# Layer 1 turns x into token order in its tiles 8 to 11, and five whole weight slots in x replace two in its leading columns

## The chip, the cores and the metric

One Trainium2 chip; the kernel runs on its 8 cores at once, each with its own columns of the sequence. The metric is the time of the slowest core in device microseconds: the median of three runs for the kernel before, and for one execution that was also profiled the span from the first to the last instruction beside it.

## What is computed

One inference step of a two-layer trunk. Every layer projects the normalised x with one wide matrix, feeds three mixers with the parts (attention in a window of 128 with learned sinks; pooling over windows of 2, 4, 8 and 16; a spatial gate over chunks of 128), and projects their gated outputs back:

```python
for l in range(DEPTH):                                    # 2
    h = rmsnorm(x, norm_pre[l])                           # D_MODEL 2048
    z = h @ w_in[l]                                       # 2048 x 5120
    q, k, v, g_att, xb, g_pool, u, vs, g_sgu = split(z)
    a = window_attention(rope(q), rope(k), v, sinks)      # 16 heads of 64, 4 for keys and values
    b = pool_mix(xb) * pool_scale                         # matmul by group with pool_w
    c = u * (tril(w_s) @ layernorm(vs) + b_s)             # 4 heads
    y = concat(a * silu(g_att), b * silu(g_pool), c * silu(g_sgu)) @ w_out[l]   # 2048 x 2048
    x = x + rmsnorm(y, norm_post[l])
```

This is done for 512 prompt positions and for 8 sequences of 4 sample positions with caches. The outputs are x of both kinds, the new keys, values and pooling rows, and the normalised v of the spatial gate. Everything is float32.

## The kernel before, in words

**Tiles and halves.** Each core has 64 prompt positions and one sample sequence of its own, and in layer 0 also the positions before them that its window needs: x is [128, 16, 324], features on partitions in 16 groups, 324 columns. A layer's weights are 56 tiles of 128 output columns (0 to 3 keys and values, 4 to 7 the spatial v, 8 to 15 queries, 16 to 19 pooling, 20 to 23 u, 24 to 39 gates, 40 to 55 the output projection). SP loads each tile in two halves of 512 KB; half m = 2 x tile + 0 or 1. All of layer 0's halves, and layer 1's from tile 8 on, are split: ScalarE writes the rounded upper part of a half (`w_hi`, L978), VectorE the rest (`w_lo`, L1268), and TensorE takes three products of them (layer 0: L873 to L878; layer 1: L852 to L854, in groups of four tiles with the tokens as rows). Layer 1's tiles 0 to 7 take the raw weights (L870).

**The raw ring.** In layer 0 a half lands in one of five slots `w`; in layer 1 in one of ten: those five, two in the leading 128 columns of x (strided, 512 B a run), one in `vn`, two behind what layer 1 needs of `mix`. Half m takes slot m % 5 or m % 10. `load_half` (L561 to L580, on SP) waits until the slot's last half was split or used; the two slots in `mix` wait for all of the new x (`x_ready`). Behind the raw slots stand the split ones, three in layer 0 and five in layer 1. SP issues everything in the order written: in layer 0 tile 4 is preceded by `load_turn` (cos, sin, ident), `load_tables` (masks, wmask, tri, inv, g_post) and `load_attention`, tile 6 by `load_pooling`, `load_spatial`, `load_norm` twice and `load_bias`. Before that, SP waits after the very first piece of weights until it has landed (`w_first`).

**Side work.** `side_plan` (L169 to L200) says after which tile and which group of 16 TensorE does a small job: scores, turns, values, pooling products (`pm`), the turn of v (`vt`), the turn of the sample probabilities (`spt`), the turn of x to token order (`xt`). Four side banks hold the results in a written order of turns; a job waits until ScalarE or VectorE has emptied the bank's last user. `xt` reads x and fills the bank in tiles 14, 16, 18 and 20 of layer 1, and ScalarE copies it to `x_tok`, which the end adds y to.

**Loops.** ScalarE and VectorE run a loop over m with the splits of the tiles one (layer 0) or two (layer 1) ahead, the stages of attention by their step, the windows of pooling, and the evacuation of finished tiles. Constants name the steps: `PM0` (pool products), `MASK_AT` (VectorE's masking of the spatial weights, L1402), `WIN_AT` (windows, L1388 to L1395). At the end y is added in four quarters of 512 columns, and SP stores each in two pieces.

Of the kernel before, what the change touches and what calls it, by code (L numbers as in the profile page):

```python
# [26 lines left out]
ALU = mybir.AluOpType  # L27
# [3 lines left out]
P = 128  # L31
# [42 lines left out]
RAW1, RAW2 = 5, 10  # L74
# [29 lines left out]
NTAB, NATT, NMIX, OUTS = 6, 4, 8, (8, 4)  # L104
# [62 lines left out]
def side_plan(l):  # L167
# [8 lines left out]
    for i in range((s + HB + 1) // 2):  # L176
        at(VS0 + 1, 1, ("vt", i))
# [71 lines left out]
def program(nc, xt, w_units, cos_t, sin_t, mask_t, smask_t, inv_t, wmask_t, tri_t, ident_t, g_pre_t, g_post_t, g_row,  # L249
            kc, vc, kc_rows, vc_rows, state_t, sink_t, ssink_t, pool_w, pscale_t, ln_g, ln_b, wt_t, wts_t, bs_t,  # L250
            y_out, k_out, v_out, pool_out, vn_out, nk_s, nv_s):
    with ExitStack() as ctx:
# [75 lines left out]
        with ExitStack() as second:  # L328
# [10 lines left out]
        w += [mix_flat[:, KT * NF[1] + i * HK * P:KT * NF[1] + (i + 1) * HK * P].rearrange("p (t c) -> p t c", c=P) for i in range(2)]  # L339
        sq_flat = sq[:, :, :].rearrange("p e n -> p (e n)")  # L340
# [11 lines left out]
        w_landed = [sem(f"w_landed{j}") for j in range(RAW2)]  # L352
        tab_in, rot_in, ident_in, g_in, att_in, mix_in, out_done, y_done = (sem(n) for n in (
            "tab_in", "rot_in", "ident_in", "g_in", "att_in", "mix_in", "out_done", "y_done"))
# [170 lines left out]
        def _(sp):  # L525
            def load_tables():
                for dst, src in ((mask[:, :, :], mask_t), (smask[:, :], smask_t), (wmask[:, :, :], wmask_t), (tri[:, :], tri_t),
# [34 lines left out]
            def load_half(l, n, hf):  # L562
# [7 lines left out]
                elif slot >= RAW2 - 2:  # L570
# [3 lines left out]
                if (l, n, hf) == (0, 0, 0):  # L574
# [3 lines left out]
                    sp.wait_ge(w_first, 16)  # L578
# [26 lines left out]
            for l in range(DEPTH):  # L605

                late = (RAW1 + 1) // 2
                for n in range(NB):
                    if l == 0 and n == VS0:
                        load_turn()  # L610
                        load_tables()
                        load_attention(0)
                    if l == 0 and n == VS0 + 2:
                        load_pooling(0)
                        load_spatial(0)
                        load_norm(0, 0)
                        load_norm(0, 1)
# [40 lines left out]
            for i, q in enumerate((3, 0, 1, 2)):  # L658
# [1131 lines left out]
```

## Time and profile before

| | us |
|---|---|
| median of 3 runs | 575.02 (573.54 to 575.29) |
| the profiled execution, its own time | 575.01 |
| its span on the slowest core (core 0) | 573.2 |
| spans of the eight cores | 555.8 to 573.2 |
| busy on core 0: TensorE, VectorE, ScalarE | 530.9, 415.4, 370.4 |
| moved by DMA on core 0 | 127.48 MB, 222 GB/s over the span |

Busy time of TensorE (PE) is modelled, since matmuls overlap; PEld is the load of its weights. A row of a timeline has start, duration, line, operation and tiles, and in brackets the idle time before it with what ended it. A row of the chain has start, duration and what the end of the kernel hung on there; DMA stands for the time from a transfer's issue to its landing. SPq is SP's queue.

### The profile page before, as it was taken

The numbers are of one execution on the slowest core, as the hardware profiler recorded it, in microseconds if no ns is written. First come the engines' busy times: TensorE is split into PE (matmuls) and PEld (weight loads), VectorE is DVE, ScalarE is ACT, GpSimd is POOL, SyncE is SP. The second block draws the span as 40 slices with busy tenths as digits, with TensorE's granted clock in tenths as the row PEclk, the third lists the DMA queues.
The fourth block names the chain that finished last, engine by engine and source line by source line (L and its number), as shares of the span: only waits on it lengthen the run. The fifth ranks groups of instructions, "written<-read, shape, count | busy, mean of one in ns | idle before, by whom it ended". The sixth has DMA issues, their size and how long they took to land.

```text
span 573.2 us, 9157 instructions; the slowest of 8 cores (555.8 to 573.2 us)
## 1 busy us (share of the span) xinstructions
PE 530.9 (93%) x3290; PEld 448.1 (78%) x3290; DVE 415.4 (72%) x783; ACT 370.4 (65%) x686; POOL 0.5 (0%) x8
## 2 busy tenths in 40 slices
PE   7899899999899999999999999996798799998974
PEld 7898899988788899999999999973465366664542
DVE  1885768878878767777666658446899985796665
ACT  2773778877856765666655537546768876685752
POOL 0000000000000000000000000000000000000000
PEclk9999899999979999999999999999989988998998
DMA  7999789974554589798989765999999997999982
GB/s 148 293 293 219 199 220 215 208 208 148 148 148 128 145 175 260 193 244 217 220 221 248 184 178 133 269 255 261 301 301 288 295 303 212 240 257 284 336 229 73
DMA packets 62892, 127.48 MB, mean 222 GB/s; under 512 B 8404, under 2 KB 34532, under 8 KB 62780
## 3 DMA queue, kind: packets, MB, share of 16 engines
q1 hardware_dynamic: 62704, 126.89, 82.5%
q8 instruction: 26, 0.43, 0.3%
q14 instruction: 18, 0.15, 0.1%
q10 hardware_dynamic: 144, 0.02, 0.0%
HBM read 125.63 MB, written 1.77 MB: 222 GB/s over the span
## 4 chain that ended last, share of the span: by engine, by line
PE 57%; DMA 17%; DVE 11%; ACT 7%; issue 4%; SPq 2%; DVEq 0%; ACTq 0%
PE z L873 24%; PE z L878 11%; DMA w<-in_w_units 8%; DVE w_lo L1268 6%; PE z L870 6%; DMA mix<-in_w_units 5%; DMA vn<-in_w_units 5%; ACT w_hi L978 4%; PE z L852 3%; PE z L854 3%; PE z L853 3%; PE side L676 1%; SPq L545 1%; PE side L758 1%; DVE zz L1323 1%
## 5 line engine op out<-in xcount | busy, mean ns | idle before, releaser
L1268 DVE TENSOR_TENSOR w_lo<-w,w_hi 128x1024 fp32r<-128x1024 f32 (+1 forms) x159 | 192.6, 1219 | 74.2 <-ACT w_hi L978 71.9
L978 ACT ACTIVATE w_hi<-w 128x1024 fp32r<-128x1024 f32 (+1 forms) x159 | 166.5, 1051 | 59.2 <-PE z L878 25.5
L878 PE MATMUL z<-hs,w_lo 128*128 128x196 f32 (+3 forms) x768 | 202.5, 264 | 0.0
L873 PE MATMUL z<-hs,w_hi 128*128 128x392 f32 (+1 forms) x640 | 198.2, 373 | 0.0
L878 PEld LDWEIGHTS z<-hs,w_lo 128*128 128x128 f32 x768 | 149.0, 194 | 0.0
L873 PEld LDWEIGHTS z<-hs,w_hi 128*128 128x128 f32 x640 | 121.2, 189 | 5.8 <-issue 5.3
L852 PE MATMUL z<-w_hi,h 128*68 128x512 f32 (+1 forms) x128 | 54.0, 422 | 6.1 <-DVE w_lo L1268 4.0
L853 PE MATMUL z<-w_lo,h 128*68 128x512 f32 (+1 forms) x128 | 51.8, 405 | 0.0
L854 PE MATMUL z<-w_hi,h 128*68 128x512 f32 (+1 forms) x128 | 51.8, 405 | 0.0
L876 PE MATMUL z<-hs,w_hi 128*128 128x324 f32 (+1 forms) x128 | 40.2, 314 | 7.9 <-DVE w_lo L1266 3.0
L988 ACT ACTIVATE zl<-z 128x196 f32<-128x196 f32 (+1 forms) x48 | 16.0, 332 | 37.4 <-PE z L878 37.4
L877 PE MATMUL z<-hs,w_hi 128*128 128x324 f32 (+1 forms) x128 | 39.5, 309 | 0.0
L873 PE MATMUL z<-mix_late,w_hi 128*128 128x392 f32 x128 | 38.2, 362 | 0.0
L852 PEld LDWEIGHTS z<-w_hi,h 128*68 128x68 f32 (+1 forms) x128 | 18.6, 145 | 20.8 <-DVE w_lo L1268 6.2
L852 PE MATMUL z<-w_hi,mix 128*68 128x512 f32 x64 | 26.3, 411 | 6.8 <-DVE w_lo L1268 4.0
L876 PEld LDWEIGHTS z<-hs,w_hi 128*128 128x128 f32 x128 | 25.5, 199 | 8.9 <-DVE w_lo L1266 3.2
L878 PE MATMUL z<-mix_late,w_lo 128*128 128x196 f32 x128 | 32.3, 252 | 0.0
L1268 DVE TENSOR_TENSOR w_lo<-x,w_hi 128x1024 fp32r<-128x1024 f32 x19 | 23.1, 1221 | 11.3 <-ACT w_hi L978 11.3
L978 ACT ACTIVATE w_hi<-x 128x1024 fp32r<-128x1024 f32 x19 | 20.1, 1056 | 15.3 <-DMA x<-in_w_units 14.3
L978 ACT ACTIVATE w_hi<-mix 128x1024 fp32r<-128x1024 f32 x20 | 20.8, 1056 | 13.5 <-PE z L854 6.8
L1268 DVE TENSOR_TENSOR w_lo<-mix,w_hi 128x1024 fp32r<-128x1024 f32 x20 | 24.1, 1219 | 6.0 <-ACT w_hi L978 6.0
L854 PEld LDWEIGHTS z<-w_hi,h 128*68 128x68 f32 (+1 forms) x128 | 18.5, 145 | 12.4 <-issue 1.3
(203 smaller groups left out, 777.8 us busy)
## 6 DMA issues: line engine op xcount, KB each, us to landing
w<-in_w_units SPq DMA_DIRECT2D x168, 512.0 KB, 7.7
x<-in_w_units SPq DMA_DIRECT2D x22, 512.0 KB, 13.8
mix<-in_w_units SPq DMA_DIRECT2D x22, 512.0 KB, 8.7
vn<-in_w_units SPq DMA_DIRECT2D x11, 512.0 KB, 10.9
x<-in_xt SPq DMA_DIRECT2D x7, 324.0 KB, 9.9
w<-in_w_units SPq DMA_DIRECT2D x2, 256.0 KB, 6.8
poolw<-in_pool_w SPq DMA_DIRECT2D x2, 256.0 KB
lnp<-in_ln_g SPq DMA_DIRECT2D x2, 256.0 KB
```

What stands on the lines that cost most here:

```text
L545: sp.dma_start(dst, src).then_inc(mix_in, 16)
L852: pe.matmul(o, hi, w_h, start=(k == 0), stop=False)
L853: pe.matmul(o, hi, w_l, start=False, stop=False)
L854: mm = pe.matmul(o, lo, w_h, start=False, stop=(k == KT - 1))
L870: return pe.matmul(out, w[LANDS[(l, n, hf)][0]][:, j, :], rhs(None), start=(i == 0), stop=(i == KT - 1))
L873: pe.matmul(out, hi, rhs(None), start=(i == 0), stop=False)
L876: pe.matmul(out, hi, rhs(0), start=(i == 0), stop=False)
L877: pe.matmul(out, hi, rhs(1), start=False, stop=False)
L878: return pe.matmul(out, lo, rhs(0), start=False, stop=(i == KT - 1))
L978: act.activation(w_hi[WHERE[(l, n, hf)]][:, c:HK, :], w[slot][:, c:HK, :], ACT.Copy).then_inc(w_hi_ready, 1)
L988: act.activation(zl[:, n % 2, 0:c], Z[n % NZ][:, c:2 * c], ACT.Copy).then_inc(lo_ready, 1)
L1268: dve.tensor_tensor(w_lo[WHERE[at]][:, c:HK, :], w[LANDS[at][0]][:, c:HK, :], w_hi[WHERE[at]][:, c:HK, :].bitcast(F32), ALU.subtract).then ...
```

## The change

The first 32 halves of layer 1 follow a written list of slots 0 to 9, in which the two in x's leading columns come only at the start; from half 32 on (tile 16) a cycle of 13 slots has five new ones, whole rows of 4 KB a partition over all of x. For that `xt` moves to tiles 8 to 11, and SP waits for its four turns and the last split of a leading-column slot before half 32. The tables of layer 0, except cos, sin and ident, are loaded before tiles 7 to 19. The wait for `w_first` goes. Some steps move: `spt` of layer 0 and with it `spv` one tile later, `vt` of layer 0 one tile later, the pool products of layer 1 into tiles 28 and 29, the masking in layer 0 from step 7 to 20, the preparation of the sinks to step 15. At the end SP stores three pieces of y and ScalarE's queue two.

```diff
-RAW1, RAW2 = 5, 10
+RAW1, RAW2, RAW3 = 5, 10, 15
+RAW_FIRST = (0, 1, 2, 3, 4, 5, 6, 7, 0, 1, 2, 3, 8, 9, 4, 5, 6, 7, 0, 1, 2, 3, 8, 9, 4, 7, 0, 1, 2, 3, 8, 9)
+RAW_TURN = (10, 11, 12, 13, 14, 4, 7, 0, 1, 2, 3, 8, 9)
-A0, S0, PM0 = (16, 20), (16, 22), (24, 26)
-WIN_AT, MASK_AT, BN_AT, STD_AT, LN_AT = ((19, 1), (21, 2)), 7, (16, 12), (20, 15), ((23, 1), (25, 2))
+A0, S0, SPT_AT, PM0 = (16, 20), (16, 22), (23, 28), (24, 28)
+WIN_AT, MASK_AT, BN_AT, STD_AT, LN_AT = ((19, 1), (21, 2)), (20, 7), (16, 12), (20, 15), ((23, 1), (25, 2))
-NTAB, NATT, NMIX, OUTS = 6, 4, 8, (8, 4)
+NMASK, NTAB, NATT, NMIX, OUTS = 2, 4, 4, 8, (8, 4)
+SINK_AT, VT_AT = (15, VS0), (VS0 + 2, VS0 + 1)
...
-        at(VS0 + 1, 1, ("vt", i))
+        at(VT_AT[l], 1, ("vt", i))
-    at(s0 + 6, 2, ("spt", 0))
-    at(s0 + 7, 2, ("spv", 0))
+    at(SPT_AT[l], 2, ("spt", 0))
+    at(SPT_AT[l] + 1, 2, ("spv", 0))
-        at(PM0[l] + g, 10, ("pm", g))
+        at(*((PM0[0] + g, 10), (PM0[1] + g // 2, 2 + 8 * (g % 2)))[l], ("pm", g))
-            at(14 + 2 * q, 8, ("xt", q))
+            at(Q0 + q, 8, ("xt", q))
+def raw_slot(l, m):
+    if l == 0:
+        return m % RAW1
+    return RAW_FIRST[m] if m < len(RAW_FIRST) else RAW_TURN[(m - len(RAW_FIRST)) % len(RAW_TURN)]
-        _slot = _m % (RAW1, RAW2)[_l]
+        _slot = raw_slot(_l, _m)
+        x_flat = x[:, :, :].rearrange("p t n -> p (t n)")
+        w += [x_flat[:, i * HK * P:(i + 1) * HK * P].rearrange("p (t c) -> p t c", c=P) for i in range(RAW3 - RAW2)]
...
-                elif slot >= RAW2 - 2:
+                elif RAW2 - 2 <= slot < RAW2:
                     sp.wait_ge(x_ready, KT)
-                    sp.wait_ge(w_first, 16)
...
                     if l == 0 and n == VS0:
                         load_turn()
+                    if l == 0 and n == VS0 + 3:
+                        load_masks()
+                    if l == 0 and n == VS0 + 5:
+                        load_attention(0)
+                    if l == 0 and n == VS0 + 7:
+                        load_pooling(0)
+                    if l == 0 and n == XB0 - 2:
                         load_tables()
-                        load_attention(0)
-                    if l == 0 and n == VS0 + 2:
-                        load_pooling(0)
+                    if l == 0 and n == XB0:
                         load_spatial(0)
-                        load_norm(0, 0)
-                        load_norm(0, 1)
+                    if l == 0 and XB0 + 1 <= n <= XB0 + 2:
+                        load_norm(0, n - XB0 - 1)
+                    if l == 0 and n == XB0 + 3:
                         load_bias(0)
+                    if l == DEPTH - 1 and 2 * n == len(RAW_FIRST):
+                        for q in range(4):
+                            b, turn = SIDE[(l, "xt", q)]
+                            sp.wait_ge(side_full[b], turn + 1)
+                        low_ready(sp, (l,) + divmod(max(m for m, v in enumerate(RAW_FIRST) if v in (5, 6)), 2))
...
-            for i, q in enumerate((3, 0, 1, 2)):
+            for i, q in ((0, 3), (1, 0), (3, 2)):
                 sp.wait_ge(x_ready_v, i + 1)
-                for r0, r1 in ((0, CB), (CB, NF[1])):
-                    sp.dma_start(y_out[r0:r1, q * 4 * P:(q + 1) * 4 * P], x_tok[r0:r1, q * 4 * P:(q + 1) * 4 * P]).then_inc(y_done, 16)
+                c = slice(q * 4 * P, (q + 1) * 4 * P)
+                sp.dma_start(y_out[0:CB, c], x_tok[0:CB, c]).then_inc(y_done, 16)
...
+                    act.wait_ge(x_ready_v, 3)
+                    act.dma_start(y_out[0:CB, 4 * P:8 * P], x_tok[0:CB, 4 * P:8 * P]).then_inc(y_done, 16)
+                    act.wait_ge(x_ready_v, 4)
+                    act.dma_start(y_out[CB:nf, :], x_tok[CB:nf, :]).then_inc(y_done, 16)
...
+                    dve.wait_ge(tab_in, 16 * NTAB)
                     dve.wait_ge(mix_in, 16 * NMIX * (l + 1))
...
-                    if m == MASK_AT:
+                    if m == MASK_AT[l]:
                         for hh in range(4):
                             mask_weights(hh)
```

## Rows read from the trace of the kernel before

**Rows 1.** The cores: span and mean granted clock of each.

```profile
core 0: 573.2 us, clock 0.973
core 1: 562.2 us, clock 0.985
core 2: 555.8 us, clock 0.987
```

**Rows 2.** Core 0: length; busy PE, PEld, DVE, ACT, POOL; PEclk, DMA share, GB/s.

```profile
42.50:73.30 30.80, 27.18 (x208) 26.60 (x209) 20.44 (x35) 16.96 (x32) 0.00 (x0) 0.94 0.84 217
73.30:118.50 45.20, 45.20 (x318) 44.03 (x316) 35.07 (x68) 37.85 (x71) 0.00 (x0) 1.00 0.94 212
118.50:180.30 61.80, 58.55 (x396) 49.94 (x398) 50.60 (x148) 43.20 (x116) 0.00 (x0) 0.94 0.52 153
180.30:338.20 157.90, 157.90 (x1095) 153.98 (x1096) 111.81 (x189) 95.84 (x174) 0.00 (x0) 1.00 0.81 202
338.20:381.30 43.10, 43.05 (x317) 42.69 (x317) 24.93 (x73) 22.25 (x62) 0.00 (x0) 1.00 0.81 222
381.30:412.90 31.60, 25.37 (x112) 13.74 (x110) 23.75 (x40) 21.48 (x26) 0.00 (x0) 1.00 0.95 279
412.90:485.00 72.10, 64.54 (x321) 39.18 (x322) 61.96 (x132) 53.34 (x100) 0.00 (x0) 0.91 0.92 279
485.00:564.70 79.70, 72.87 (x316) 42.47 (x314) 58.00 (x56) 52.23 (x62) 0.00 (x0) 0.98 0.93 256
```

**Rows 3.** The same of core 2, whose stages begin and end earlier.

```profile
41.90:70.60 28.70, 25.43 (x208) 25.04 (x209) 21.77 (x35) 18.60 (x33) 0.00 (x0) 1.00 0.82 245
70.60:115.80 45.20, 45.20 (x318) 44.03 (x316) 35.08 (x68) 37.87 (x71) 0.00 (x0) 1.00 0.88 217
...
377.20:400.90 23.70, 23.68 (x112) 14.36 (x110) 19.77 (x31) 16.68 (x19) 0.00 (x0) 1.00 1.01 299
400.90:469.30 68.40, 60.95 (x321) 36.58 (x322) 61.39 (x132) 54.20 (x100) 0.00 (x0) 0.98 0.97 298
469.30:545.60 76.30, 71.14 (x317) 42.10 (x315) 57.99 (x56) 52.45 (x62) 0.00 (x0) 1.00 0.92 266
```

**Rows 4.** The chain that ended last, in order of time: start, us, what.

```profile
1.21 6.75 DMA w<-in_w_units
...
9.30 8.06 DMA w<-in_w_units
...
36.13 4.37 SPq L545
...
42.95 14.54 DMA w<-in_w_units
...
377.70 13.94 DMA w<-in_w_units
...
541.34 13.69 DMA vn<-in_w_units
```

**Rows 5.** SP's own waits: us in total, times, longest.

```profile
SPq L580 <- DVE w_lo L1268: 356.1, 153, 11.0
```

**Rows 6.** Timeline of TensorE: start, us, line, operation, tiles, count.

```profile
155.92 0.52 PE L676 MATMUL side<-ident,ps 16*128 16x16 f32 x8 [1.80 <-ACT pt L1007]
...
343.64 13.51 PE L870 MATMUL z<-h,w 128*128 128x196 f32 x80
...
406.58 0.60 PE L676 MATMUL side<-ident,x 128*68 128x128 f32 x4
```

**Rows 7.** What touches the tile of spatial weights: VectorE's masking, ns min/median/max.

```profile
L1402 DVE TENSOR_TENSOR wt<-wt,wmask x8: 214/284/352, 69.8 to 383.9; 128x192 f32<-128x192 f32 x4, 128x64 f32<-128x64 f32 x4
```

**Rows 8.** Timeline of SP: start, us to issue them, line, transfers.

```profile
355.06 0.81 SPq L580 DMA_DIRECT2D mix<-in_w_units  x2
...
567.23 4.17 SPq L661 DMA_DIRECT2D out_y<-h  x8
```

**Rows 9.** Waits from 338 to 565 us: us in total, times, longest.

```profile
ACT w_hi L978 <- DMA x<-in_w_units: 14.3, 9, 5.5
ACT w_hi L978 <- DMA w<-in_w_units: 8.4, 15, 1.6
```

More of the change, by code:

```diff
@@ L351, in program @@
         w_first, hi_first, lo_first = sem("w_first"), sem("hi_first"), sem("lo_first")
-        w_landed = [sem(f"w_landed{j}") for j in range(RAW2)]
-        tab_in, rot_in, ident_in, g_in, att_in, mix_in, out_done, y_done = (sem(n) for n in (
-            "tab_in", "rot_in", "ident_in", "g_in", "att_in", "mix_in", "out_done", "y_done"))
+        w_landed = [sem(f"w_landed{j}") for j in range(RAW3)]
+        mask_in, tab_in, rot_in, ident_in, g_in, att_in, mix_in, out_done, y_done = (sem(n) for n in (
+            "mask_in", "tab_in", "rot_in", "ident_in", "g_in", "att_in", "mix_in", "out_done", "y_done"))
         set_up, kv_used, half_used, z_ready, z_free, evac_done = (sem(n) for n in (
@@ L525, in _, with load_masks @@
         def _(sp):
+            def load_masks():
+                for dst, src in ((mask[:, :, :], mask_t), (smask[:, :], smask_t)):
+                    sp.dma_start(dst, src).then_inc(mask_in, 16)
             def load_tables():
-                for dst, src in ((mask[:, :, :], mask_t), (smask[:, :], smask_t), (wmask[:, :, :], wmask_t), (tri[:, :], tri_t),
+                for dst, src in ((wmask[:, :, :], wmask_t), (tri[:, :], tri_t),
                                  (inv[:, :, :].rearrange("p g n -> p (g n)"), inv_t.rearrange("g n -> (g n)").partition_broadcast(P)),
@@ L1199, in _ @@
                         swap_halves(m - VS0 - 3)
-                    g = m - PM0[l]
-                    if 0 <= g < 4:
+                    for g in range(4):
+                        if m != PM0[l] + (g if l == 0 else g // 2):
+                            continue
                         act.wait_ge(mix_in, 16 * NMIX * (l + 1))
@@ L1205, in _ @@
                         side.freed(act.activation(mixes[l][:, 8 + g, 0:nf], side.bank("pm", g)[:, 0:nf], ACT.Copy, scale=pscale[:, g:g + 1]), "pm", g)
-                    q = (m - 15) / 2
-                    if l == DEPTH - 1 and q in range(4):
-                        q = int(q)
+                    q = m - Q0
+                    if l == DEPTH - 1 and 0 <= q < 4:
                         side.wait_full("xt", q)
@@ L1539, in _ @@
                     evacuate(n)
-                dve.wait_ge(att_in, 16 * NATT * (l + 1))
-                if l == 0:
-                    dve.wait_ge(tab_in, 16 * NTAB)
-                for e in range(2):
-                    for i in range(2):
-                        own.mark(dve.tensor_scalar(sink_h[i * HD:(i + 1) * HD, :, e], sink[e * HD:(e + 1) * HD, :, i], -1.0, None, ALU.mult))
-                own.mark(dve.tensor_scalar(ssink[:, :], ssink[:, :], -1.0, None, ALU.mult))
-                for m in range(VS0, STEPS[l]):
+                for m in range(VS0, STEPS[l]):
+                    if m == SINK_AT[l]:
+                        dve.wait_ge(att_in, 16 * NATT * (l + 1))
+                        for e in range(2):
+                            for i in range(2):
+                                own.mark(dve.tensor_scalar(sink_h[i * HD:(i + 1) * HD, :, e], sink[e * HD:(e + 1) * HD, :, i], -1.0, None, ALU.mult))
+                        own.mark(dve.tensor_scalar(ssink[:, :], ssink[:, :], -1.0, None, ALU.mult))
+                        own.settle()
+                        dve.wait_ge(mask_in, 16 * NMASK)
                     v = unit_at(l, m, (0, 0))
```

9 lines of the change are left out of this document (5 added, 4 removed).

## Prediction

> **What bounds the kernel now.** I read the cores first, then a table by stage of the slowest core and of the fastest, then the chain of waits, then the queue of SyncE (SP) and single waits where the chain names them. A tile is one of the 56 units of a layer, a half one of its two 512 KB weight loads; half m belongs to tile m/2.
>
> Core 0 sets the time (573.2 us) and core 2 is 17 us ahead [rows 1]. In three stages of core 0 TensorE is hardly ever idle: 73.3 to 118.5 (45.2, the same on core 2), 180.3 to 338.2 (157.9, none idle) and the first eight tiles of layer 1 (43.05 of 43.10). Those are TensorE's own, and nothing that only speeds up transfers shortens them [rows 2, 3]. The gap comes from other stages. From 42.5 to 73.3 TensorE is busy 27.2 of 30.8 at a granted share of 0.94 of the clock; core 2 does it in 28.7, with 25.4 busy at full clock. Tiles 8 to 15 of layer 1 take 31.6 against 23.7, tiles 16 to 31 72.1 against 68.4 (VectorE busy 62.0 and 61.4: that stage is VectorE's), tiles 32 to 55 79.7 against 76.3, where TensorE's own work on core 2 is 71.1 [rows 2, 3]. The chain says what the losses hang on: three transfers in the first 58 us, the third of 14.5 us right behind SP's table loads, and in layer 1 transfers of 13.9 and 13.7 us [rows 4]. From half 23 (issued 377.70, landed 391.64) to half 107 (landed 555.03) it is 84 halves in 163.4 us, 1.945 us a half, ring stalls included [rows 4]. So layer 0 is TensorE's, apart from the start, the table burst and one stall in the attention; layer 1 changes between transfers, VectorE and TensorE.
>
> **The change, part by part** (times of core 0).
>
> *Start.* SP no longer waits for the first piece of weights (issued 1.21, landed 7.96), so half 1's loads go out 5.4 us sooner (2.6 for 8.0). The chain's last wait on a landing is half 2's, at 17.36 [rows 4]; after that the engines feed each other. Ahead of half 2's end stand 2.3 MB, of which about 0.5 have landed at 7.96; the rest at 279 GB/s [rows 2] needs 6.4 us, so 14.4 instead of 17.4. Split and sum of the tiles in between must keep up, so I take -2 of the 3. Bounds: -5.4, and +0.9 should the first 256 KB share the engines with what follows.
>
> *The table burst.* All 2.7 MB of tables (from the shapes in the code) but cos, sin and ident leave the gap between halves 7 and 13. Half 12 took 14.54 us instead of the 8.06 of half 2 [rows 4]. With halves 8 to 13 loaded in time the stage falls to TensorE's work, 25.4 at full clock [rows 3]: -5.4 on core 0, -3.3 on core 2. The first turns of v moving one tile back are the same work. Bounds -3.3 and -5.5 (27.2 busy less the 1.8 that 0.06 of the clock costs over 30.8 us).
>
> *The tables' new place.* Eighteen issues now stand between the weight loads of tiles 7 to 19. SP spends most of its time waiting for a raw slot (356 us in 153 waits [rows 5]), so their issue time (4.37 us at worst, for a small one behind a full queue [rows 4]) is mostly hidden; their bytes are not. SP runs three or four tiles ahead, so they fall mostly into 73.3 to 118.5, where TensorE is never idle at 212 GB/s [rows 2]; layer 1 shows 279 at the same DMA share, so there is room for 67 GB/s x 45.2 us = 3.0 MB against 2.7 MB. That says 0. The other end: the old burst cost 6.5 us for 1.6 MB, 4 us a MB, so 10.9 for all if nothing is hidden. Nearer the first, since five raw and three split halves stand ahead of TensorE: +3. VectorE's new waits on the tables (windows from tile 19, mask at tile 20) have the splits queued behind them, and TensorE waits for those; the last table is issued some three tiles (5 us each [rows 2]) before, so 0.
>
> *Attention of layer 0.* TensorE idles 1.80 us at 155.92, because the turn of the sample probabilities stands right behind one whose bank ScalarE frees late [rows 6]; the stage is granted 0.94 of the clock, so 7.4 us of it at the lower of the two levels (1.2 GHz), 3.7 us lost [rows 2]. The turn now comes one tile later. The masking of the weights (four of 0.35 us and a small one [rows 7]) comes into tile 20 on VectorE, which is busy 50.6 of 61.8 here. Bounds -5.5 (1.80 + 3.7) and +2 (the stall stays, the masking is added). I take -2.5.
>
> *Turn of layers.* Half 8 needed all of x written (issued 355.06 [rows 8]); it now takes slot 0 and needs TensorE's first 16 matmuls of the 80 that take 13.51 from 343.64, so 346.3 [rows 6]: 8.7 us sooner, then one half per 2.7 us as slots 0 to 3 come free. The next stage, tiles 8 to 15, then loses its waits and goes from 31.6 towards core 2's 23.7. The four turns of x move into it: 4 x 0.60 on TensorE [rows 6]. 23.7 + 2.4 = 26.1: -5.5. Bounds 0 and -7.9. The turns share a bank with the turns of v of the spatial mixer and ScalarE empties it behind two splits, so TensorE at half 19 needs half 23 landed: up to four halves (7.8 us) if transfers are late, nothing if half 8's 8.7 us hold; that is why 0 stays an end.
>
> *Tiles 16 to 31.* VectorE's work there is unchanged. Core 2 shows 68.4 for it; three x turns leave, while two of the four pool products now wait for ScalarE within two tiles. -3; bounds -6 and +2.
>
> *The ring.* From half 32 on thirteen slots instead of ten, all in whole 4 KB rows. Between halves 18 and 31 it has only eight. The waits put a price on the strided pair in x: ScalarE waited 14.3 us in 9 waits for halves there, 8.4 in 15 for those in w [rows 9], 1.59 against 0.56 each; two in ten halves make 0.2 us a half, and 1.945 becomes 1.74. At tile 32, thirteen halves stand ready; 35 and the last gain table (36 in all) take 62.6 us, and TensorE needs the last about 4 us before its 71.5 are over. So it isn't kept waiting: 79.7 to 71.5, -8.2. Bounds -3.4 (core 2's 76.3) and -8.6.
> The Trainium skill (DMA: Bandwidth & Descriptors, Specifications) puts the least run for line rate at 512 B, which is what the strided slots have; by it those slots lose nothing, 36 halves take 70 us, 2.5 more than there is, and the forecast would be 553.5 us; the waits per half say otherwise here.
>
> *End.* Eight issues of y on SP in 4.17 us [rows 8] become three there and two on ScalarE's queue: three issues of 0.5, -1.5; bounds 0 and -2. Nothing is queued behind ScalarE's two waits.
>
> Sum: -2 - 5.4 + 3 - 2.5 - 5.5 - 3 - 8.2 - 1.5 = -25.1, a span of 548.1. The execution read took 575.01 us for its span of 573.2 and is the median of the runs (575.02): +1.8, 549.9. Core 2 by the same steps (-2 - 3.3 + 3 - 2.5 + 2.4 - 5.2 - 1.5) comes to 546.7, so the cores draw together; for the slowest of eight I add 1: **551**.
>
> **The rivals.**
> *Transfers stay the pace of layer 1.* For it: DMA share 0.92 to 0.95 in all its later stages, and of the pair of cores 0 and 1 one is 11 us behind the other [rows 1, 2], as if what one gains the other loses. Against: tiles 16 to 31 take 68.4 on core 2, whose transfers are earlier, for 72.1 on core 0, so most of that stage does not follow them [rows 2, 3]. Then every landing comes earlier by layer 0's 6.9 and half 8's 8.7 and no more: 573.2 - 15.6 - 1.5 + 1.8 = 558.
> The Trainium skill (HBM Reference, Specifications) has two cores share a memory domain, some 358 GB/s each when both stream; the 279 to 299 GB/s of layer 1 stay below it [rows 2, 3], and no row tells whether that share is what binds.
>
> *The tables stall tiles 8 to 19.* For it: DMA share already 0.94 there. Against: the room worked out above. With +10.9 for +3 and +2 for -2.5: 551 + 12.4 = 563.
>
> *Slower: the ring starves at half 32.* SP waits there for all four x turns and a split, and every later load is queued behind it. If halves 24 to 31 are used up by then, the ring starts from empty: 13.9 us from issue to landing [rows 4], and eight slots in place of ten at that latency are 1.74 for 1.39 us a half over 14 halves, 5 more. Half-clock after the stall, 1.7. Then the terms of layer 1 are gone: -2 - 5.4 + 3 - 2.5 - 1.5 + 20.6 = +12.2, 587 us. It decides from a stall of 8.4 us, what the rest gives. Against it: when the x turns are done TensorE has eight halves in hand, 12 us at its 71.1/48 = 1.5 each.
>
> **How the numbers follow.** My forecast 0.62 (541 to 557 by its bounds), transfers 0.17, tables 0.12, slower 0.06, and 0.03 that losses eat it all up. A measurement tells 0.3% (1.7 us) from no change. Faster 0.91, same 0.03, slower 0.06. The range takes in the first two rivals, with the upper end of the table case: 538 to 567; below lies only the case that nearly all terms come at their better ends.
>
> **What would show it.** Right: no transfer over 9 us in the chain before 60 us; TensorE's idle time from 42 to 72 under 1 us; half 8 issued some 9 us before x's last tile is written; no idle SP-paced gap at half 32; halves landing well ahead of their splits until the last tiles; TensorE busy over 95% of tiles 32 to 55. Wrong: TensorE idle in tiles 9 to 17 (tables); ScalarE waiting for transfers in layer 1 as long as the 14.3 + 8.4 us of now (transfers); a stall over 5 us at tiles 15 to 18 (ring); the clock at its lower level in more stretches than now.

## The result, and the profile after

The change was measured at 566.07 us (564.92 to 566.43, four runs) against 574.71 (573.54 to 575.29) for the kernel before: a ratio of 0.9845, interval 0.981 to 0.9881. The forecast was 551, so of 24 us only 9 showed. In each of those four executions two or three pairs of neighbouring cores had a mean granted clock of 0.93 to 0.94; in the profiled one that is 0.81 through most of layer 1. Measured again on three chips (runs a2, c1 and d3 below) the same kernel took 556.98, 554.73 and 554.57 us (medians); against the kernel before beside it the ratios were 0.9665 [0.9603, 0.9727], 0.9741 [0.9707, 0.9775] and 0.9672 [0.9626, 0.9719]. Ratios, here and below, leave out on both sides the executions that took over 1.5% more than the fastest of their kernel or had one die slower at a lower clock, nearly all of which show such cores.

The cores of the profiled execution of after (566.43 us), answering to [rows 1]:

```profile
core 0: 553.1 us, clock 0.990
core 1: 545.8 us, clock 0.986
core 2: 564.6 us, clock 0.934
core 3: 562.6 us, clock 0.935
core 4: 562.4 us, clock 0.934
core 5: 559.5 us, clock 0.937
core 6: 543.9 us, clock 0.990
core 7: 547.7 us, clock 0.989
```

This is the view to read first: two kinds of cores, and the mean clock tells which. Cores 0, 1, 6 and 7 end at 544 to 553, around the 548.1 that the sum gave for one core; cores 2 to 5 end at 559 to 565, at a mean clock that no core of the profile of before has (0.972 is its lowest). The busy time by stage of core 0, answering to [rows 2] in the same columns:

```profile
0.00:41.50 41.50, 35.94 (x218) 35.20 (x219) 26.14 (x42) 26.18 (x47) 0.52 (x8) 1.00 0.84 239
41.50:66.50 25.00, 25.00 (x209) 24.79 (x208) 17.83 (x24) 16.46 (x29) 0.00 (x0) 1.00 0.80 204
66.50:113.20 46.70, 45.44 (x318) 44.17 (x316) 35.19 (x72) 37.32 (x69) 0.00 (x0) 1.00 0.95 221
113.20:173.30 60.10, 55.92 (x397) 47.68 (x396) 52.27 (x155) 43.68 (x116) 0.00 (x0) 1.00 0.55 179
...
374.40:400.20 25.80, 25.15 (x124) 15.45 (x122) 19.51 (x30) 19.80 (x24) 0.00 (x0) 1.00 0.96 287
400.20:467.90 67.70, 59.70 (x310) 35.67 (x310) 61.62 (x133) 51.30 (x96) 0.00 (x0) 0.97 0.97 308
467.90:545.20 77.30, 72.20 (x316) 42.92 (x314) 58.22 (x56) 52.87 (x62) 0.00 (x0) 0.98 0.85 249
545.20:553.10 7.90, 0.00 (x0) 0.00 (x0) 3.51 (x7) 1.70 (x4) 0.00 (x0) 0.74 0.31 71
```

Tiles 4 to 7 now have TensorE busy 25.00 of 25.00 at full clock: the table burst is gone. Tiles 8 to 16 pay 1.5 us for it. Layer 1's tiles 8 to 15 went from 31.6 to 25.8; half 8, the first of theirs, is now issued into a slot `w` at 339.65, which is 8.5 us sooner than before when both are counted from the end of layer 0:

```profile
339.65 8.29 SPq L596 DMA_DIRECT2D w<-in_w_units  x4
```

Of core 2, the slowest, the four stages of layer 1:

```profile
335.40:384.90 49.50, 49.44 (x317) 49.08 (x317) 28.87 (x81) 25.96 (x67) 0.00 (x0) 0.86 0.82 243
384.90:414.20 29.30, 28.88 (x125) 17.77 (x123) 21.23 (x34) 20.68 (x27) 0.00 (x0) 0.81 0.90 289
414.20:482.00 67.80, 65.50 (x309) 39.64 (x310) 60.28 (x129) 51.05 (x93) 0.00 (x0) 0.81 0.92 294
482.00:556.70 74.70, 73.18 (x316) 44.56 (x314) 57.98 (x56) 52.59 (x62) 0.00 (x0) 0.93 0.88 252
```

PEclk tells it: the first eight tiles of layer 1, 43.1 us on every core of before, take 49.5, nearly all of it TensorE busy. It is not waiting, it is slow. Against cores 1 and 6, which never had this clock, it costs 6.4 us there, 3.4 in tiles 8 to 15 and 3.2 in tiles 32 to 55, where TensorE sets the pace, and 0.3 in tiles 16 to 31, which are VectorE's: 13.3 us in all.

The chain of waits of core 2, its transfers (start, us; answering to [rows 4]):

```profile
5.82 10.68 DMA w<-in_w_units
81.58 11.35 DMA w<-in_w_units
...
98.53 11.81 DMA w<-in_w_units
```

Among its longest pieces no transfer of layer 1 is left; those at 81.58 and 98.53 stand among the tables' new places. The first is half 2's, and it is over the 9 us that the prediction set as a sign for the time before 60 us. On core 0 a transfer of layer 1 is left, at the very end:

```profile
512.82 22.64 DMA mix<-in_w_units
```

Later the changed kernel was profiled again (run a2) with all cores at full clock. The terms of the forecast against both executions (us; core 0 from the profiles before and after, means of the eight cores from before and a2). Core 0 was the slowest core of before, so its differences are larger than those of the means; what the sum gives as a level, such as 26.1 for tiles 8 to 15 or 71.5 for tiles 32 to 55, can be held against both.

| stage | forecast | core 0 | mean of the cores |
|---|---|---|---|
| start to tile 3 | -2 | 42.5 to 41.5 | 43.4 to 41.6 |
| layer 0, tiles 4 to 7 | -5.4 | 30.8 to 25.0 | 28.9 to 24.9 |
| 8 to 16 | +3 | 45.2 to 46.7 | 45.2 to 47.1 |
| 17 to 24 | -2.5 | 61.8 to 60.1 | 61.5 to 61.1 |
| layer 1, 8 to 15 | -5.5 | 31.6 to 25.8 | 27.4 to 25.9 |
| 16 to 31 | -3 | 72.1 to 67.7 | 69.0 to 68.5 |
| 32 to 55 | -8.2 | 79.7 to 77.3 | 79.2 to 71.8 |
| end | -1.5 | 8.5 to 7.9 | 9.2 to 7.9 |
| span | 548.1 | 573.2 to 553.1 | 564.8 to 550.0 |

### The profile page after: what moved, and what is told of

Its sections match the earlier page's. It is cut to its first block, busy times and chain, and to the rows that moved or that the text cites. A ratio compares the mean times of both kernels' runs of the same rounds, so it can differ in the third digit from the quotient of the medians.

```text
span 564.6 us, 9170 instructions; the slowest of 8 cores (543.9 to 564.6 us)
## 1 busy us (share of the span) xinstructions
PE 541.5 (96%) x3290; PEld 461.0 (82%) x3290; DVE 415.2 (74%) x783; ACT 371.5 (66%) x686; POOL 0.5 (0%) x8
## 4 chain that ended last, share of the span: by engine, by line
PE 68%; DVE 14%; DMA 6%; ACT 5%; issue 4%; SPq 1%; DVEq 0%; ACTq 0%
PE z L901 20%; PE z L906 12%; PE z L898 7%; DVE w_lo L1300 7%; DMA w<-in_w_units 6%; PE z L880 6%; PE z L882 6%; PE z L881 6%; PE z L904 3%; PE z L905 3%; ACT w_hi L1006 2%; PE side L704 2%; DVE zz L1355 1%; PE side L709 1%; DVE prob L1453 1%
## 5 line engine op out<-in xcount | busy, mean ns | idle before, releaser
L1300 DVE TENSOR_TENSOR w_lo<-w,w_hi 128x1024 fp32r<-128x1024 f32 (+1 forms) x151 | 183.3, 1219 | 66.1 <-ACT w_hi L1006 64.1
L1006 ACT ACTIVATE w_hi<-w 128x1024 fp32r<-128x1024 f32 (+1 forms) x151 | 158.3, 1051 | 58.7 <-PE z L906 27.7
L880 PE MATMUL z<-w_hi,h 128*68 128x512 f32 (+1 forms) x128 | 57.2, 447 | 0.6 <-DVE w_lo L1300 0.4
L882 PE MATMUL z<-w_hi,h 128*68 128x512 f32 (+1 forms) x128 | 55.3, 432 | 0.0
L881 PE MATMUL z<-w_lo,h 128*68 128x512 f32 (+1 forms) x128 | 55.3, 432 | 0.0
L904 PE MATMUL z<-hs,w_hi 128*128 128x324 f32 (+1 forms) x128 | 39.6, 309 | 4.0 <-DVE w_lo L1298 3.6
L1300 DVE TENSOR_TENSOR w_lo<-x,w_hi 128x1024 fp32r<-128x1024 f32 x33 | 39.3, 1219 | 4.9 <-ACT w_hi L1006 4.7
L1006 ACT ACTIVATE w_hi<-x 128x1024 fp32r<-128x1024 f32 x33 | 34.1, 1054 | 8.7 <-PE z L882 8.0
L905 PE MATMUL z<-hs,w_hi 128*128 128x324 f32 (+1 forms) x128 | 38.8, 303 | 0.0
L880 PEld LDWEIGHTS z<-w_hi,h 128*68 128x68 f32 (+1 forms) x128 | 20.3, 159 | 13.5 <-issue 2.8
L882 PEld LDWEIGHTS z<-w_hi,h 128*68 128x68 f32 (+1 forms) x128 | 20.3, 159 | 13.1
L904 PEld LDWEIGHTS z<-hs,w_hi 128*128 128x128 f32 x128 | 24.9, 194 | 4.7 <-DVE w_lo L1298 3.8
L881 PEld LDWEIGHTS z<-w_lo,h 128*68 128x68 f32 (+1 forms) x128 | 20.5, 160 | 10.0
L898 PE MATMUL z<-h,w 128*128 128x196 f32 (+1 forms) x160 | 26.4, 332 | 0.1
## 6 DMA issues: line engine op xcount, KB each, us to landing
x<-in_xt SPq DMA_DIRECT2D x7, 324.0 KB, 11.5
```

What stands on the lines that cost most here:

```text
L880: pe.matmul(o, hi, w_h, start=(k == 0), stop=False)
L881: pe.matmul(o, hi, w_l, start=False, stop=False)
L882: mm = pe.matmul(o, lo, w_h, start=False, stop=(k == KT - 1))
L898: return pe.matmul(out, w[LANDS[(l, n, hf)][0]][:, j, :], rhs(None), start=(i == 0), stop=(i == KT - 1))
L904: pe.matmul(out, hi, rhs(0), start=(i == 0), stop=False)
L905: pe.matmul(out, hi, rhs(1), start=False, stop=False)
```

## The experiments

Times are medians of all executions of a kernel; ratios are against the kernel before on the same chip. Below, a core counts as one at the lower clock where its mean over the execution is under 0.955, and a spell is a stretch in which TensorE is granted 1.2 GHz, half its clock.

**Is the lower clock the change's, and which half of the change brings what?** Four kernels on one chip. The first two are the kernels themselves.

> The kernel before, unchanged, to see the granted clock of all its cores in more executions beside the other kernels of this call. After the change four of the eight cores were granted 0.81 of the clock from about 345 to 505 us, which the profiled execution of before does not show on any core. Theory Q (the change brings that clock): no core of before under 0.965 in its executions, about 575 us. Theory P (the clock comes and goes whatever the kernel): some executions have cores with a mean clock of about 0.92 to 0.94 here too.

> The changed kernel, unchanged, on the same chip. Theory Q: cores with a mean clock of 0.93 to 0.94 in every execution, 564 to 567 us. Theory P: executions without such cores, and then 553 us or less (core 0, at 0.99, had a span of 553.1).

The third keeps layer 1 as it was, in short:

```diff
-    return RAW_FIRST[m] if m < len(RAW_FIRST) else RAW_TURN[(m - len(RAW_FIRST)) % len(RAW_TURN)]
+    return m % RAW2
-            at(Q0 + q, 8, ("xt", q))
+            at(14 + 2 * q, 8, ("xt", q))
-PM0 = ... (24, 28)
+PM0 = ... (24, 26)
```

> Only what the change does in layer 0 (no wait after the first piece, the tables spread over tiles 7 to 19, the later turn of the sample probabilities, masking and sinks); layer 1's ring, the turn of x, the pool products and the end are those of before. By the stages of core 0 (25.0 for 30.8 in tiles 4 to 7, 46.7 for 45.2, 60.1 for 61.8, start 1.0 less) some 7 us less than before: 567 to 568 without the lower clock. Theory Q1 (layer 0 without its idle stretches brings the clock): cores at 0.93 to 0.94, and then 575 us or more. Theory Q2 (layer 1's loads bring it): none.

The fourth keeps layer 0 as it was, in short:

```diff
+                    sp.wait_ge(w_first, 16)
                         load_turn()
+                        load_masks()
+                        load_tables()
+                        load_attention(0)
...
-SPT_AT = (23, 28)   MASK_AT = (20, 7)   SINK_AT, VT_AT = (15, VS0), (VS0 + 2, VS0 + 1)
+SPT_AT = (22, 28)   MASK_AT = (7, 7)    SINK_AT, VT_AT = (VS0, VS0), (VS0 + 1, VS0 + 1)
```

> Only what the change does in layer 1 (ring of thirteen, turn of x in tiles 8 to 11, pool products, the end); layer 0 is that of before. By the stages of core 0 (25.8 for 31.6, 67.7 for 72.1, 77.3 for 79.7, end 0.6 less) some 13 us less than before: 561 to 563 without the lower clock. Theory Q1: no core under 0.965. Theory Q2: cores at 0.93 to 0.94 and 570 us or more.

How often a pair of cores had a mean of 0.92 to 0.94: the kernel before in 3 of 6 executions of a1 and in 5 of 11 beside it; after in 1 of 6 (569.0, the others 555.27 to 558.16); layer 0 alone in none of 6; layer 1 alone in 2 of 6. Theory Q falls here: the lower clock comes to the kernel before as well. Since it does, these counts do not tell Q1 from Q2.

The times: the kernel before 579.52 us, against itself 1.0 [0.9908, 1.0093]; layer 0 alone 571.64, 0.9908 [0.9829, 0.9986]; layer 1 alone 562.0, 0.9744 [0.9674, 0.9815]. The product of the two parts is 0.9654, for 0.9665 of both together. So the parts add up within their intervals, and the larger one is layer 1's.

Over the five chips where the clock of each core was recorded beside these kernels, the kernel before had one or two such pairs in 22 of 57 executions, and in 3 more a whole die at means of 0.82 to 0.92. The changed one had a pair in 1 of 18, and two or three in 4 of 4 where it was first measured. On the three chips that ran both some cores had such a clock in 16 of 39 executions before and in 1 of 18 after. So these runs and the first ones point opposite ways, and whether the change has any part in how often the clock falls is not shown. In the profiled executions that have it, the six slow cores (2 to 5 of after, 2 and 3 of a4) go to 0.81 between 343 and 347 us after their own first instruction, in layer 1's first tiles, and leave it 160 to 161 us later; the two cores of a pair go and come within 0.4 us of each other. Why it came in all of the first four executions stays open.

**What the stages do at full clock.** Busy time by stage of a2: of core 1, which runs almost without a hitch (tiles 8 to 16 of layer 0; 8 to 15, 16 to 31, 32 to 55 of layer 1), and of core 7, which has one in tiles 8 to 16 of layer 0:

```profile
core 1 of [0, 1, 2, 3, 4, 5, 6, 7], span 546.9 us
...
67.10:113.30 46.20, 45.71 (x318) 44.20 (x317) 35.40 (x72) 37.48 (x70) 0.00 (x0) 1.00 0.95 229
...
374.10:400.10 26.00, 25.32 (x125) 15.46 (x123) 19.56 (x31) 20.37 (x26) 0.00 (x0) 1.00 0.97 316
400.10:467.60 67.50, 60.95 (x309) 36.66 (x310) 61.48 (x132) 50.64 (x94) 0.00 (x0) 0.95 0.94 305
467.60:539.10 71.50, 69.98 (x316) 42.46 (x314) 57.93 (x56) 52.74 (x62) 0.00 (x0) 1.00 0.88 265
...
core 7 of [0, 1, 2, 3, 4, 5, 6, 7], span 553.5 us
...
67.50:118.10 50.60, 46.26 (x318) 44.27 (x317) 35.26 (x72) 37.17 (x69) 0.00 (x0) 1.00 0.97 230
```

Tiles 32 to 55 take 71.5, the number forecast, with TensorE busy 69.98 of it. Who waited for transfers there (us in total, times, longest), the two longest of core 0 of before, where it is 13.6 us in all (2.9 more in w, 1.8 in mix), and all of core 1 of a2:

```profile
ACT w_hi L978 <- DMA x<-in_w_units: 5.7, 3, 3.2
ACT w_hi L978 <- DMA vn<-in_w_units: 3.2, 2, 2.8
```

```profile
ACT w_hi L1006 <- DMA x<-in_w_units: 1.4, 2, 1.1
ACT w_hi L1006 <- DMA mix<-in_w_units: 1.0, 1, 1.0
```

Over the eight cores ScalarE waited 10.8 to 15.0 us for transfers in this stage before, and 0 to 5.6 in a2.

And the place where the ring might have starved, half 32's tile, in the timeline of core 7 of a2:

```profile
407.30 4.63 DVE L1300 TENSOR_TENSOR w_lo<-x,w_hi 128x1024 fp32r<-128x1024 f32 x4
...
408.67 0.43 PE L880 MATMUL z<-w_hi,h 128*84 128x512 f32 x1 [2.06 <-DVE w_lo L1300]
```

TensorE does stand still there for 2.06 us, on all eight cores, but for VectorE's split, which comes late behind other VectorE work; the half itself had landed at 399.60, nine microseconds before.

**Stride or number?** The prediction priced the ring by the strided slots alone. Two rings tell that apart.

```diff
-RAW_TURN = (10, 11, 12, 13, 14, 4, 7, 0, 1, 2, 3, 8, 9)
+RAW_TURN = (10, 11, 4, 7, 0, 1, 2, 3, 8, 9)
```

> The changed kernel with three of its five new slots left out: from half 32 on ten slots, as many as before, but all in whole rows. The prediction priced the ring by the strided slots alone (0.2 us a half). Theory S (the strided runs were the cost): tiles 32 to 55 stay at 71.5 to 73 us on cores at full clock, 555 to 558 us in all. Theory N (the number of slots was the cost): 77 to 80 us there, as in the kernel before (75.7 to 82.8), and 562 to 565 us in all.

```diff
-RAW1, RAW2, RAW3 = 5, 10, 15
+RAW1, RAW2, RAW3 = 5, 10, 14
...
-RAW_TURN = (10, 11, 12, 13, 14, 4, 7, 0, 1, 2, 3, 8, 9)
+RAW_TURN = (10, 11, 12, 13, 4, 7, 0, 1, 2, 3, 8, 9)
...
-        w += [x_flat[:, i * HK * P:(i + 1) * HK * P].rearrange("p (t c) -> p t c", c=P) for i in range(RAW3 - RAW2)]
+        w += [x[:, t:t + HK, c:c + P] for c in (0, P) for t in (0, HK)]
```

> The changed kernel with four strided slots (512 B a run) in x in place of the five whole ones: from half 32 on twelve slots, four of them strided, the reverse of the other ring. Theory S: one strided slot in three costs more than the one in five of before, so tiles 32 to 55 take 77 us or more, 562 us or more in all. Theory N: 71.5 to 73 us there, 555 to 558 us in all.

Ten whole slots: 560.55 us, 0.9773 [0.9701, 0.9845]; tiles 32 to 55 took 76.9 on the mean, 77.2 to 78.9 on six cores and about 73 on two. Twelve with four strided: 562.37, 0.9809 [0.9729, 0.9888]; 76.3 on the mean. Tiles 32 to 55 on core 0 of the ten whole, its busy time and then its waits for transfers there:

```profile
469.30:548.20 78.90, 71.29 (x316) 41.91 (x314) 58.29 (x56) 52.89 (x62) 0.00 (x0) 1.00 0.89 259
```

```profile
ACT w_hi L1006 <- DMA w<-in_w_units: 8.7, 8, 3.5
...
ACT w_hi L1006 <- DMA mix<-in_w_units: 2.2, 3, 1.7
```

The same of the twelve with four strided:

```profile
473.20:549.40 76.20, 71.54 (x316) 41.87 (x314) 58.39 (x56) 52.91 (x62) 0.00 (x0) 1.00 0.94 270
```

```profile
ACT w_hi L1005 <- DMA w<-in_w_units: 4.8, 7, 1.1
ACT w_hi L1005 <- DMA x<-in_w_units: 3.6, 4, 1.2
```

Both theories hold a part. Against 78.4 in before (a1), ten slots in whole rows, with the rest of the change beside them, save 1.5; three more slots save the other 5.1 (76.9 to 71.8; b3 and b4, with thirteen on the chip of b1, stood at 72.4 and 71.9). Strided slots do cost, though how much is an estimate: on a straight line from ten whole slots to thirteen, twelve would stand at 73.5, and with four strided they stand at 76.3, 2.8 more. The packets say the same: in tiles 32 to 55 one of 512 B took 27 ns and one of 4096 B 159 (medians, all cores of before and of b2), so eight short ones take 216 ns for the same bytes. And in before and a1 a strided half queued behind another landed 2.2 us after it on the mean, a whole one 1.8 to 1.9. The Trainium skill (DMA: Bandwidth & Descriptors, Specifications) puts the least run for line rate at 512 B, by which these four should cost nothing; 216 for 159 ns speaks against it here.

**The attention that gained nothing.**

```diff
-MASK_AT = (20, 7)
+MASK_AT = (26, 7)
```

> The changed kernel with VectorE's masking of the spatial weights in layer 0 at step 26, behind the attention, in place of step 20. Tiles 17 to 24 gained 0.4 us where 2.5 were forecast (61.5 before, 61.1 after, means of the cores). Theory M (the masking that came into tile 20 took the gain): 59.5 us there on the mean of the cores, and no idle time of 1.1 us before the value products of tile 21. Theory T (the later turn only moved the stall): 60.5 to 61.5, the 1.1 us stay.

553.55 us, 0.9661 [0.9567, 0.9755]; tiles 17 to 24 took 59.6 on the mean, as theory M had it; but the wait before the value products stayed (1.03 to 1.28 us on the eight cores), as theory T had it. How much the masking costs goes by the execution: four profiles of the changed kernel have 60.4 to 61.1 there, so 0.8 to 1.5. The stage on core 0, no spell at the lower level of the clock left in it:

```profile
110.50:170.00 59.50, 55.93 (x397) 47.74 (x396) 51.34 (x150) 43.68 (x116) 0.00 (x0) 1.00 0.55 177
```

In a2 the stall of 1.80 us at the turn of the sample probabilities [rows 6] had become one of 1.1 before the value products on all eight cores, and on five of them another of 0.79 at the turn: moved and divided, not removed. In b3 that second one is gone. On core 1 of a2:

```profile
151.47 0.44 PE L786 MATMUL side<-pt,v_tok 128*64 128x128 f32 x4 [1.11 <-issue]
...
158.32 0.52 PE L704 MATMUL side<-ident,ps 16*128 16x16 f32 x8 [0.79 <-ACT pt L1035]
```

**The tables' new place.**

```diff
-                    if l == 0 and XB0 + 1 <= n <= XB0 + DEPTH:
-                        write_cache(n - XB0 - 1)
+                    if l == 0 and GB0 + 2 <= n < GB0 + 2 + DEPTH:
+                        write_cache(n - GB0 - 2)
```

> The changed kernel with the four copies of old cache rows (0.5 MB read and written) issued before tiles 26 and 27 of layer 0 in place of 17 and 18, where the new places of the tables crowd the queue. Tiles 8 to 16 took 47.1 us on the mean of the cores after the change (45.2 to 50.6) for 45.2 before, and halves 28, 32 and 34 landed as they were needed. Theory B (bytes: too many in this stretch): 45.2 to 46.5 us on the mean, and 1 to 2 us less in all than the changed kernel. Theory L (issue order and latency of the tables themselves): 47 us still.

553.48 us, 0.9653 [0.9588, 0.9717]; tiles 8 to 16 took 46.4 on the mean, within theory B's bounds, though still 45.2 to 48.6. It decides nothing: the changed kernel itself had 46.1 and 46.3 there in two of its other profiles. Four more kernels on another chip:

> The changed kernel, unchanged, as the measure for the other kernels of this call, and for the granted clock on one more chip. With all cores at full clock 555 to 558 us; with a pair of cores at 0.81 of the clock for 160 us in layer 1, 564 to 569 us. If that clock belongs to the change, its share of executions is higher here than in the runs of the kernel before beside it; if it comes whatever the kernel, it is not.

> The changed kernel with the masking of layer 0 at step 26 and the copies of old cache rows before tiles 26 and 27, both together. The masking alone took tiles 17 to 24 from 61.1 to 59.6 us on the mean of the cores, the copies alone tiles 8 to 16 from 47.1 to 46.4. If they add up: 2 to 3 us less than the changed kernel beside it. If the later stages take back what the earlier give (VectorE busier in tiles 25 on): 0 to 1 us less.

```diff
-NMIX = 8
+NPOOL, NMIX = 3, 5
-                    if l == 0 and n == XB0:
+                    if l == 0 and n == XB0 + 2:
                         load_spatial(0)
-                    if l == 0 and XB0 + 1 <= n <= XB0 + 2:
+                    if l == 0 and XB0 + 3 <= n <= XB0 + 4:
...
-                    dve.wait_ge(mix_in, 16 * NMIX * (l + 1))
+                    dve.wait_ge(pool_in, 16 * NPOOL * (l + 1))
```

> As the kernel with masking and copies late, and besides, the spatial weights, the two norm vectors and the bias of layer 0 (1.29 MB) are issued two tiles later (tiles 18 to 21) with a count of their own, so that the windows of pooling need only the pooling's loads. If bytes crowd tiles 8 to 16: 45.2 to 45.6 us there on the mean and another 0.5 to 1 us less. If they only crowd tiles 17 to 24 in their place (VectorE's normalisation waits for the norm vectors): no less than the kernel with masking and copies late, or more.

```diff
+                    sp.wait_ge(w_first, 16)
```

> The changed kernel with SP's wait for the first piece of weights put back, the rest of the change kept. The start to the end of tile 3 took 43.4 us on the mean of the cores before and 41.6 after; the forecast was 2 less. If the wait is the cause: 43.4 there and 1 to 2 us more in all. If the start is quicker for another reason, such as the tables that no longer follow at tile 4: 41.6 still.

After: 554.73 (0.9741 [0.9707, 0.9775]). Masking and copies late: 553.69 (0.9712 [0.969, 0.9733]). Tables later too: 553.55 (0.9707 [0.9685, 0.973]). The wait back: 557.74 (0.9772 [0.9744, 0.9801]), with 43.1 us from the start to tile 3 for 41.3 in c1 (means of the cores), so the start's term is this wait.

The kernel with the tables later reached 45.2 in tiles 8 to 16 on all eight cores and 59.3 for 60.9 in tiles 17 to 24, and yet its cores end at 547.1 on the mean for 547.8: five of eight took 69.8 to 70.5 in tiles 16 to 31, where two of c1 took over 68. What layer 0 gave, layer 1 took back here. The same kernel in d2 below has it on three cores and ends at 547.2 for 548.9 beside it, so how much is taken back goes by the execution. Core 3, the slowest of c3:

```profile
66.40:111.60 45.20, 45.20 (x318) 44.03 (x317) 35.67 (x73) 37.84 (x71) 0.00 (x0) 1.00 0.94 240
...
398.00:468.20 70.20, 61.07 (x309) 36.34 (x310) 61.86 (x132) 52.82 (x97) 0.00 (x0) 0.95 0.97 292
468.20:544.50 76.30, 72.19 (x316) 42.98 (x314) 58.12 (x56) 52.77 (x63) 0.00 (x0) 0.98 0.90 254
```

**Who takes it back?** This kernel leaves out half of each load from tile 16 of layer 1 on, and does the same work on what lies in the slots:

```diff
-                sp.dma_start(w[slot], src).then_inc(w_landed[slot], 16)
+                t1 = HK // 2 if l and 2 * n >= len(RAW_FIRST) else HK
+                sp.dma_start(w[slot][:, 0:t1, :], src[:, 0:t1, :]).then_inc(w_landed[slot], 16)
```

> The kernel with masking, copies and tables late, which leaves out half of every load of layer 1 from half 32 on (four of the eight groups of rows; the splits and products run on what lies in the slots, so the work of the engines is the same). There tiles 8 to 16 had come to 45.2 us on all cores, yet tiles 16 to 31 rose from 67.5 to 70 us on five of eight cores, in each pair of neighbours on one at least. Theory C (the two cores of a pair compete for transfers, and what one gains in layer 0 it loses there): with half the bytes 67.5 us in tiles 16 to 31 and 71.5 in tiles 32 to 55 on all cores, the slowest within 2 us of the mean, 548 us or less in all. Theory V (VectorE's order of work makes the stalls): 70 us still on several cores and 553 in all.

> The kernel with masking, copies and tables late once more, beside the changed kernel, since 553.55 against 554.73 us in the runs before is less than their spread. If it is faster: some 1 us less than the changed kernel beside it. If its gain in layer 0 is all given back in layer 1: the same within 0.5 us.

> The changed kernel beside it on one more chip, as measure and for the granted clock. So far a pair of cores at 0.81 of the clock showed in all four of its first executions, in one of twelve on two other chips, and in 14 of 35 executions of the kernel before on three other chips. If the change brings that clock, it shows in more than half of the executions here; if it comes whatever the kernel, in no more of them than of the kernel before.

Half the bytes: 550.95 (0.9602 [0.9531, 0.9673]); tables later 553.81 (0.9667 [0.9601, 0.9733]); after 554.57. Tiles 32 to 55 came to 71.5 or 71.6 on all eight cores, so there the loss is transfers; halving them takes 3 us off the whole. Tiles 16 to 31 stayed at 70.2 or 70.3 on three cores, so there it is not. Theory C's number holds for one stage only, and that it is the other core of the pair that takes the transfers is not shown. What divides the cores in tiles 16 to 31 shows in ten microseconds of d1, of core 1 (70.2) and of core 4 (67.5):

```profile
core 1 of [0, 1, 2, 3, 4, 5, 6, 7], span 548.5 us
...
425.00:435.00 10.00, 9.19 (x43) 5.43 (x44) 9.47 (x32) 6.77 (x13) 0.00 (x0) 0.83 0.78 137
...
core 4 of [0, 1, 2, 3, 4, 5, 6, 7], span 545.7 us
...
425.00:435.00 10.00, 9.19 (x51) 5.44 (x51) 9.47 (x32) 7.99 (x16) 0.00 (x0) 1.00 0.45 139
```

Both began the stage at 398.9, both are busy 9.19 us, but core 1 does 43 matmuls and core 4 does 51: core 1 has a spell there, behind TensorE's wait of 2.16 us for VectorE. Both cores have that wait, in the same row at the same time; only one has the spell:

```profile
425.81 0.90 PE L797 MATMUL side<-kct,q_smp 64*16 64x132 f32 x8 [2.16 <-DVE sm L1454]
```

In all profiles of a2, c3, d1, d2 and d3 each core above 67.6 us has a spell that begins 19 to 30 us into this stage, and none at 67.5 has. One of them, on core 5 of c3, comes before this wait, behind another (1.82 us, for ScalarE). Can the wait be taken away?

```diff
-"ss": (2 + i, i)[l]
+"ss": 2 + i
```

> The kernel with masking, copies and tables late, and in layer 1 the scores of the sample positions in side banks 2 and 3, which the early turn of x has left free there, in place of banks 0 and 1, where TensorE waits 2.15 us at tile 22 for VectorE's masked maxima to read the scores of the prompt. On the cores that take 69 to 72 us for tiles 16 to 31 the granted clock falls to 1.2 GHz just behind that wait, about 28 us into the stage; on those that take 67.5 it does not. Theory W (that wait brings the spell): no such spell, and 67.5 us or less on all cores, some 2 us less in all, 551 to 552. If the wait only moves to the next job that needs VectorE: some cores at 69 us or more still, and 553.5.

```diff
-S0 = (16, 22)
+S0 = (16, 23)
```

> The same kernel with the scores of the sample positions of layer 1 one tile later (tile 23) in their old banks, so that VectorE has a tile's time to read the prompt's scores first. Theory W: as for the other banks, 67.5 us or less in tiles 16 to 31 on all cores, 551 to 552 in all. If the prompt's next scores (tile 24) then wait for the sample's: the wait of 2 us stands there, 69 us or more on some cores, 553.5 or more.

The other banks: 554.28 us (0.968 [0.9599, 0.9761]). One tile later: 561.94 (0.9838 [0.9756, 0.9921]). With the other banks a wait of 2.0 to 2.9 us stands before the next turn of probabilities, and three of eight cores have a spell there and take 69.8 to 71.7. One tile later, two waits of 4.2 and 6.0 us stand in its place, all eight cores have longer spells and take 76.9 to 78.0. Neither removes the wait; it only moves, to another job that needs VectorE. That the spells follow the waits to their new places is shown; what decides, at 2 us, on which core one falls is open.

## Why the prediction was right or wrong

**The step that failed** is the end of the sum. "548.1, +1.8, +1" has no case in which cores run at another clock than the two levels seen in before, and none of the rivals was one. What the runs showed in its place is a third level, 0.81, on four of the eight cores for 160 us of layer 1. On core 2 it cost 13.3 us; without it core 0 would have ended last, at 553.1, 11.5 us sooner: that much of the 15 between forecast and measurement. Where it stayed away, in 17 of the 18 executions of a2, c1 and d3, the kernel took 553.1 to 558.7, which bears this out. The profile of before could not show it: none of its eight cores had it. Its runs could not either, since only a time was known of them. What brings this clock stays open. The Trainium skill has a rule that bears on it (TensorE: Matmul & The Clock Gate, Part 1): a peak-current limit that takes a whole die to 13/16 of the clock once a third core of it runs dense matmuls, for as long as the load lasts. The level agrees (0.81). The rest does not: here two cores of a die had it while the other two did not, it began some 345 us after the start, and it ended while the load went on (in core 2's tiles 32 to 55 TensorE is busy 73.18 of 74.70 us, and from 508 on the clock is full again).

**The +1 for the slowest of eight** was too small as well. In the profile of before the slowest core stands 8.4 us above the mean of the cores, in a2 3.5, and over the executions of after at full clock some 4.4. The sum was worked out for one core, and came out near the mean core: 548.1, for 550.0 in a2 and 547.8 in c1. That is in part luck, since terms off both ways cancel in it: in a2 the tables cost 1.1 less than the sum has, and tiles 17 to 24 took 1.8 more (61.1 for 59.3). The slowest is the core with the most hitches, tables late in tiles 8 to 16 or a clock spell in tiles 16 to 31. This is the remaining 3.5 us.

**Start.** The -2 came near in size (1.8 on the mean, 1.0 on core 0), and it is the wait (c4), but not by the working: half 2 landed at 16.47 on core 0 of after and at 16.4 on the mean of a2, not at 14.4, and its transfer of 10.5 us is the sign that failed.

**Table burst, turn of layers** came as worked out (the table above): the burst's stage is TensorE's own 24.9 on every core, half 8 went out 8.5 us sooner for 8.7, and tiles 8 to 15 are 25.9 on nearly every undisturbed core for 26.1 forecast.

**The tables' new place** cost 0.9 to 1.9 on the mean of the cores in four profiles for 3 forecast, unevenly. c3 shows that the loads that stood there bring it: with masking and copies late and 1.29 MB of tables moved on, 45.2 on all cores. Whether by their bytes or by their place in SP's queue was not told apart. The rival of tables that stall was thus true in kind, and smaller by far than its 12.4.

**Attention, -2.5,** gave 0.4 on the mean in a2, 0.4 to 1.1 over four profiles. The stall was not removed: 1.1 of it went to the value products, and the masking moved into tile 20 cost 0.8 to 1.5 (b3).

**Tiles 16 to 31, -3,** was to bring 69.1; the mean in a2 is 68.5, and cores without the spell that begins 19 to 30 us into it take 67.5. Against the mean of before (69.0) that is a gain of 0.5: core 0 of before was simply slower here than the others.

**The ring, -8.2,** gave 7.4 on the mean, at the 71.5 named. The reason was wrong, and the right size is luck: the step laid the whole price on the strided slots, 1.03 us a strided half, and they carry less than a third of the gain (b1; by the landings 0.35 us a half). The number of slots, which the step used only for the stock at tile 32, is the larger part.

**The end** gained 1.3 on the mean and 0.6 on core 0 where 1.5 was taken.

**Rivals.** That transfers stay the pace of layer 1 fell: ScalarE's waits for them in tiles 32 to 55 were 10.8 to 15.0 us a core before and 0 to 5.6 in a2, though hitches of this kind are left, such as 8.4 us of waits on core 0 of after. That the ring starves at half 32 fell: no load was late there.

**A version that beats both** is, if any, the one with masking, copies and tables late: 553.55 and 553.81 for 554.73 and 554.57 beside it, 0.2%, less than these runs can tell.

## What to carry to other kernels

Forecast the slowest of eight cores, not one core: work out the sum for a core without hitches, and add what the slowest stands above the mean, from the profile of before and from the hitches that the change leaves. Read mean clock and span of every core of every run before believing a time; a gain of 3% and a clock of 0.81 on two cores for part of the time are about the same size. And when a ring is widened and its slots are made whole at once, price stride and number apart.

## What the runs showed of the hardware

A third level of TensorE's clock, 0.81, taken and left by both cores of a pair together, for 160 us in the profiles, with the other pair of the same die at 1.00. Mean clocks like those it gives came to the kernel before in 22 of 57 executions; six more executions, three of the kernel before and three of others, had a whole die at means of 0.80 to 0.92, and took 603 to 620 us. And two cores with the same wait of 2.16 us, in the same place, of which one falls to 1.2 GHz behind it and the other does not, a matter of 2.7 us of the stage. And packets of the weight loads: one of 512 B took 27 ns, one of 4096 B 159 (medians), so that a load in short runs holds the queue longer for the same bytes.
